# Loads of the turned expert rows divided along d instead of along the rows j

## Chip, cores and metric

One core of one Trainium2 chip. The metric is the device time of one execution in microseconds; the median of three runs is given. The profile is one further execution of the same program.

## The reference

A two-layer trunk over 256 context and 512 latent tokens with D = 1024, all in float32. Layer 0 mixes tokens by bidirectional gated linear attention (GLA), layer 1 by differential softmax attention; after each comes a PEER channel mixer: 128 x 128 = 16384 experts per layer, each one row of `peer_u` and one of `peer_v` (1024 numbers each). Every token picks 16 experts for each of 8 heads:

```
        best_s, best_j = lax.top_k(cand_s, PEER_TOPK)
        idx = jnp.take_along_axis(cand_i, best_j, axis=-1)
        ue = jnp.take(u, idx, axis=0)
        ve = jnp.take(v, idx, axis=0)
        act = jax.nn.gelu(jnp.einsum('cd,chkd->chk', xc, ue).astype(jnp.float32), approximate=False)
```

The change concerns only how the rows `u` are brought into a form from which single rows can be fetched.

## The kernel before

`build` (line 148 on) runs the program as a list of stages. All engines meet between two stages, and SyncE (SP) waits for its transfers before it comes to the meeting. The stages, in order: `modulation`; `norm`; `gla`; `project_out`; `norm`; `product_keys`; `peer` for layer 0, then `norm`, `attention`, `project_out`, `norm`, `product_keys`, `peer` for layer 1, and a last `norm`.

`peer` works on some token tiles densely, and on others by fetching single rows. The dense part needs `peer_u` with d on the partitions, so the input lies in DRAM as `peer_u[layer][j][p][c][i]` (j, i: the two halves of the expert's number, d = 128 c + p): for one j and one p the eight c and 128 i are 4 KB in one piece. The sparse part fetches whole rows of 1024 numbers by an indirect DMA from `u_rows[layer]`, a second DRAM tensor that the kernel fills itself, beside the stages ahead of `peer`. This is the work of `RowTurner` (line 321).

A **turning unit** is four rows j (a quad, `QUAD = 4`) and one half of c: 1 MB. There are 64 units for each layer (`TURN_UNITS`). For each unit:

- `load(queue, n)` (line 333) issues four DMAs on SP's queue, each 256 KB, into one of the buffers `inside[s]` (128 partitions x 2048 numbers). Partition 32 r + p' holds row j = 4 quad + r at d within the chunk = 32 a + p'; the free axis is (a, c, i).
- `turn(dve, n)` (line 346) waits on VectorE for all four loads (line 351) and for the stores that still read the halves of `outside` (line 354), and makes four 32 x 32 block transposes (line 355) into two `outside` halves.
- `follow(queue, n)` (line 359) waits on SP for the transposes, issues two stores of 512 KB to `u_rows` (line 365), and then the load of unit n + len(inside) (line 368), which so comes behind those two stores in the queue.
- `begin` (line 342) issues the loads of the first len(inside) units; `land` (line 370) waits for the last stores.

All these DMAs, and every load of weights in these stages, go through the one queue of SP, in the order in which they are issued. The units are spread like this:

| stage | units | buffers inside / outside halves | where the turns stand on VectorE |
|---|---|---|---|
| `modulation` (line 376) | 10 (`TURNED_EARLY[0]`) | 2 / 4 | all in a row; four `w_mod` loads of 2 MB (`ModTiles.load`, line 301) in between on the queue |
| `gla` (line 517 on; turner in line 586) | 54 | 2 / 2 | 6 ahead of the heads (`BEFORE`, line 967), then per head 6 in the backward half (line 915) and 6 in the forward half (line 946) |
| `project_out`, layer 0 (line 991 on) | 14 (`TURNED_EARLY[1]`) | 4 / 4 | 1 or 2 ahead of each of eight output chunks (line 1037); eight weight loads of 512 KB (lines 1009, 1014) |
| `attention` (turner in line 1084) | 40 | 2 / 4 | 8 ahead of the heads (line 1340), then 4 per head (line 1324) |
| `project_out`, layer 1 | 10 (`TURNED_LATE`) | 4 / 4 | as above |

In `gla` the heads also take 32 `w_mod` tiles of 512 KB, two at the start and then eight per head in the backward half (line 628), 2 MB of `gla_w_qkg` and 1 MB of `gla_w_v` per head; at its end SP reloads `hidden` (3 MB, line 639), whose place the turning buffers take in this stage. In `attention` a head takes 1.5 MB of `diff_w_in` (line 1098). At the start of `gla` the constants come in lines 605 to 613: `gla_w_lo` to 128 partitions, `ones_row` to one partition, `gla_w_alpha` to 33 partitions.

Of the kernel before, what the change touches and what calls it, by code (L numbers as in the profile page):

```python
# [50 lines left out]
QUAD = 4  # L51
# [235 lines left out]
class ModTiles:  # L287
# [10 lines left out]
    def load(self, sp, n, slot):  # L298

        sp.wait_ge(self.used, n + 1)  # L300
        sp.dma_start(self.w[slot].rearrange("p m c n -> p m (c n)"),
                     self.B.a["w_mod"][ds(self.first + n * self.per, self.per)].rearrange("m p c n -> p m (c n)")
                     ).then_inc(self.w_in[slot], 16)
# [17 lines left out]
class RowTurner:  # L321
# [11 lines left out]
    def load(self, queue, n):  # L333

        s = n % len(self.inside)
        quad, half = divmod(self.first + n, 2)
        for r in (0, 2, 1, 3):
            queue.dma_start(self.inside[s][32 * r:32 * r + 32, :].rearrange("p (a n) -> p a n", a=4),
                            self.src[QUAD * quad + r, :, 4 * half:4 * half + 4, :].rearrange("(a p) c i -> p a (c i)", a=4)
                            ).then_inc(self.loaded[s], 16)  # L340

    def begin(self, queue):
# [1736 lines left out]
```

## Time and profile before

| what | us |
|---|---|
| median of 3 runs | 5217.56 (5213.93 to 5222.57) |
| the profiled execution's own time | 5214.52 |
| its span, from first to last instruction | 5212.7 |
| TensorE busy | 4361.0 (84%) |
| VectorE busy | 3454.1 (66%) |
| GpSimd busy | 1825.8 (35%) |
| ScalarE busy | 1212.6 (23%) |

The span stands on its own axis: `modulation` takes it up to 105, `gla` lies from 141 to 893, `project_out` of layer 0 from 893 to 1002, `attention` from 3078 to 3596, `project_out` of layer 1 from 3596 to 3681; the two `peer` stages and the norms fill the rest. DMA share is the mean busy share of the core's 16 DMA engines; it may read a little over 1.00 where packets overlap. A packet is what one DMA engine moves for one contiguous piece. "Idle before" is the time that an engine stood still directly ahead of an instruction, with what ended it.

### The profile page before, as it was taken

To read this page: it belongs to the slowest core of one execution; us is meant where nothing else is said; L and a number is where in the kernel's file an instruction comes from. 1 tells how busy PE (TensorE), PEld (TensorE's weight loads), DVE (VectorE), ACT (ScalarE), POOL (GpSimd) and SP (SyncE) were. 2 spreads that over 40 slices of the span, in tenths; PEclk is the share of its full clock that TensorE was granted. 3 is DMA by queue.
4 is the path that set the end of the run, shared out by engine and by line. 5 is a ranking of instruction groups with operands and counts; after the bars stand their busy time and mean duration, and the time that the engine had idled before them with its cause. 6 is when DMAs were issued, how large, how long until landed. Compare 5 with 4: busy or idle time off the path is not lost. (4 is left out here: it accounts for less than half of the span.)

```text
span 5212.7 us, 54609 instructions
## 1 busy us (share of the span) xinstructions
PE 4361.0 (84%) x18847; PEld 2971.3 (57%) x18847; DVE 3454.1 (66%) x7226; ACT 1212.6 (23%) x2191; POOL 1825.8 (35%) x1652
## 2 busy tenths in 40 slices
PE   5799985793887799999999957886737777999997
PEld 4476764483555466666666625553433435666665
DVE  2256665468988877776777745675588775666665
ACT  0223321110343311111111112331212332222222
POOL 0021112022666655554555500000126774343441
PEclk9899978897999899999999979997868889999999
DMA  7577764612899999999999946667318999999995
GB/s 251 188 226 210 224 191 137 223 62 94 328 374 346 332 374 359 356 358 343 369 356 359 350 129 187 193 167 203 125 65 313 339 336 359 356 355 357 356 358 196
DMA packets 514294, 1407.95 MB, mean 270 GB/s; under 512 B 45661, under 2 KB 128605, under 8 KB 509183
## 3 DMA queue, kind: packets, MB, share of 16 engines
q1 hardware_dynamic: 329726, 733.60, 43.3%
q0 software_dynamic: 184320, 671.17, 34.0%
q8 instruction: 141, 2.31, 0.2%
q14 instruction: 107, 0.87, 0.0%
HBM read 1226.33 MB, written 178.26 MB: 269 GB/s over the span
## 5 line engine op out<-in xcount | busy, mean ns | idle before, releaser
L1623 POOL DMA_INDIRECT expert_rows<-u_rows,peer_arena x640 | 893.1, 1395 | 1311.3 <-DVE expert_rows L1897 1049.2
L1668 PE MATMUL ps<-part_arena,peer_part_arena 128*128 128x384 f32 (+1 forms) x4096 | 1034.7, 335 | 29.5 <-DVE peer_part_arena L1940 27.6
L1897 DVE SCALAR_TENSOR_TENSOR expert_rows<-expert_rows,mixer_in 128x1024 f32<-128x1024 f32 x640 | 759.9, 1220 | 125.0 <-DMA expert_rows<-u_rows,peer_arena 121.8
L1640 PE MATMUL ps<-expert_rows,peer_arena 128*128 128x512 f32 x1024 | 540.3, 680 | 329.8 <-DVE peer_arena L1905 327.5
L1630 POOL DMA_INDIRECT expert_rows<-in_peer_v,peer_arena x640 | 729.4, 1140 | 195.1 <-issue 186.0
L1668 PEld LDWEIGHTS ps<-part_arena,peer_part_arena 128*128 128x128 f32 x4096 | 698.4, 189 | 92.4 <-issue 77.6
L1677 PE MATMUL ps<-best,peer_arena 128*128 128x512 f32 x1540 | 685.3, 592 | 0.0
L1668 PE MATMUL ps<-mixer_in_parts,peer_part_arena 128*128 128x384 f32 (+1 forms) x2048 | 632.9, 309 | 0.0
L1640 PEld LDWEIGHTS ps<-expert_rows,peer_arena 128*128 128x128 f32 x1024 | 212.4, 217 | 602.4 <-issue 311.7
L1924 DVE SCALAR_TENSOR_TENSOR peer_arena<-expert_rows,peer_arena 128x1024 f32<-128x1024 f32 x381 | 489.4, 1285 | 30.5 <-DVE peer_arena L1924 2.3
L1450 POOL TENSOR_TENSOR part_arena<-peer_arena,part_arena 128x1024 fp32r<-128x1024 f32 x32 | 76.4, 2390 | 1077.8 <-ACT part_arena L1427 1077.8
L1677 PEld LDWEIGHTS ps<-best,peer_arena 128*128 128x128 f32 x1540 | 285.0, 189 | 296.0 <-issue 296.0
L1994 DVE TENSOR_TENSOR peer_arena<-peer_arena 128x384 f32<-128x384 f32 (+1 forms) x256 | 125.5, 490 | 489.3 <-ACT peer_arena L1806 480.8
L1668 PEld LDWEIGHTS ps<-mixer_in_parts,peer_part_arena 128*128 128x128 f32 x2048 | 386.5, 189 | 60.0 <-issue 60.0
L1940 DVE TENSOR_TENSOR peer_part_arena<-peer_arena,peer_part_arena 128x1024 fp32r<-128x1024 f32 x256 | 313.3, 1224 | 107.6 <-ACT peer_part_arena L1772 107.3
L1743 ACT ACTIVATE peer_arena<-peer_arena 128x2 f32<-128x2 f32 x320 | 65.1, 204 | 1367.4 <-DVE expert_rows L1897 1338.4
L980 POOL TENSOR_TENSOR mixer_arena<-mixer_arena 128x64 f32<-128x64 f32 x168 | 83.8, 499 | 733.0 <-ACT mixer_arena L826 733.0
L355 DVE STREAM_TRANSPOSE mixer_arena<-mixer_arena 128x512 f32<-128x512 f32 x296 | 184.5, 681 | 210.6 <-DMA mixer_arena<-in_peer_u 135.2
L1806 ACT ACTIVATE peer_arena<-ps 128x384 f32<-128x384 f32 (+1 forms) x256 | 111.6, 436 | 876.0 <-PE ps L1668 738.7
L1772 ACT CAST peer_part_arena<-peer_arena 128x1024 fp32r<-128x1024 f32 x256 | 265.7, 1038 | 35.5 <-DMA peer_arena<-in_peer_u 35.5
L1397 PE MATMUL ps<-ffn_in_parts,part_arena 128*128 128x512 f32 (+1 forms) x1152 | 233.6, 362 | 25.1 <-POOL part_arena L1450 25.0
L1677 PE MATMUL ps<-peer_arena 128*128 128x512 f32 x520 | 231.5, 592 | 0.0
(250 smaller groups left out, 6212.9 us busy)
## 6 DMA issues: line engine op xcount, KB each, us to landing
peer_arena<-in_peer_u SPq DMA_DIRECT2D x256, 512.0 KB
best<-in_peer_v SPq DMA_DIRECT2D x154, 512.0 KB
mixer_arena<-in_peer_u SPq DMA_DIRECT2D x296, 256.0 KB, 7.5
u_rows<-mixer_arena SPq DMA_DIRECT2D x148, 512.0 KB, 6.3
hidden<-in_peer_u SPq DMA_DIRECT2D x216, 256.0 KB, 6.3
u_rows<-hidden SPq DMA_DIRECT2D x108, 512.0 KB, 4.8
gates<-peer_arena SPq DMA_DIRECT2D x20, 2048.0 KB
peer_arena<-in_peer_v SPq DMA_DIRECT2D x52, 512.0 KB
```

The source lines that it names most:

```text
L355: dve.transpose(self.outside[t][:, b % 2 * 512:b % 2 * 512 + 512], self.inside[s].rearrange("p (a c i) -> p c a i", a=4, i=P)[:, :, :, 32 ...
L1397: mm = pe.matmul(ps[:, Q_BANK[z] + which, 0:m], w[z][:, a, c, :], B.xr[:, b, c, s0:s0 + m], start=at == 0, stop=at == len(todo) - 1)
L1623: pool.indirect_dma_start(u_ring[:, k % U_SLOTS, :], None, u_table, bass.IndirectOffsetOnAxis(u_index[s][:, m:m + 1], 0)).then_inc(u_row_i ...
L1630: pool.indirect_dma_start(v_ring[:, k % V_SLOTS, :], None, v_table, bass.IndirectOffsetOnAxis(v_index[s][:, m:m + 1], 0)).then_inc(v_row_i ...
L1640: mm = pe.matmul(ps[:, 2 + half, :], diag[m % V_SLOTS], v_ring[:, m % V_SLOTS, half * 512:half * 512 + 512], start=m == 0, stop=m == PAIRS ...
L1668: mm = pe.matmul(ps[:, 6, 0:dense_tok], left[j % len(left)][:, c, :], right[:, c, :], start=at == 0, stop=at == len(todo) - 1)
L1677: mm = pe.matmul(ps[:, 2 * n + half, :], wt[j % 2][:, n * P:n * P + P], v[j % BUFS][:, half * 512:half * 512 + 512], start=j == 0, stop=j ...
L1772: act.copy(u_high[j % 2], u[j % BUFS]).then_inc(u_rounded, 1)
L1897: dve.scalar_tensor_tensor(out=rows, in0=rows, scalar=1.0, in1=B.x[:, :, rows_at + s * P:rows_at + s * P + P], op0=ALU.mult, op1=ALU.mult, ...
L1924: dve.scalar_tensor_tensor(out=to, in0=rows, scalar=w, in1=to, op0=ALU.mult, op1=ALU.add).then_inc(y_ok, 1)
L1940: dve.tensor_tensor(u_low[j % BUFS], u[j % BUFS], u_high[j % 2].bitcast(F32), ALU.subtract).then_inc(u_split, 1)
L1994: dve.tensor_tensor(wt[j % 2].rearrange("p (n t) -> p n t", t=TG), gelu[j % 2].rearrange("p (n t) -> p n t", t=TG), g[j // QUAD % 2][:, :, ...
```

## The change

`RowTurner.load` still issues four DMAs of 256 KB per unit into the same buffer, and every number comes to the same place. Before, DMA r moved one row j to 32 partitions, four pieces of 2 KB each. After, DMA a moves one quarter of d of all four rows: one piece of 2 KB to each of the 128 partitions. In DRAM the source of one DMA is now 4 rows (512 KB apart) x 32 pieces (4 KB apart) x 2 KB; it was 32 x 4 pieces within one row.

```diff
         s = n % len(self.inside)
         quad, half = divmod(self.first + n, 2)
-        for r in (0, 2, 1, 3):
-            queue.dma_start(self.inside[s][32 * r:32 * r + 32, :].rearrange("p (a n) -> p a n", a=4),
-                            self.src[QUAD * quad + r, :, 4 * half:4 * half + 4, :].rearrange("(a p) c i -> p a (c i)", a=4)
+        for a in range(4):
+            queue.dma_start(self.inside[s][:, 512 * a:512 * a + 512],
+                            self.src[QUAD * quad:QUAD * quad + QUAD, 32 * a:32 * a + 32, 4 * half:4 * half + 4, :
+                                     ].rearrange("r p c i -> r p (c i)")
                             ).then_inc(self.loaded[s], 16)
```

## Rows read from the trace of the kernel before

**Rows 1.** The five stages with turning units, busy time by engine (windows)

```profile
core 0: us, PE busy (x) PEld busy (x) DVE busy (x) ACT busy (x) POOL busy (x), PEclk, DMA share, GB/s
13.00:105.00 92.00, 55.06 (x256) 54.83 (x256) 24.98 (x41) 0.22 (x1) 0.00 (x0) 1.00 1.01 320
141.00:893.00 752.00, 636.24 (x2952) 469.52 (x2952) 411.27 (x792) 187.61 (x285) 126.67 (x336) 0.89 0.67 198
893.00:1002.00 109.00, 90.02 (x256) 51.74 (x256) 43.65 (x73) 0.14 (x1) 0.00 (x0) 0.92 1.00 308
3078.00:3596.00 518.00, 392.11 (x1744) 244.17 (x1744) 311.52 (x527) 142.32 (x273) 0.00 (x0) 0.89 0.66 188
3596.00:3681.00 85.00, 63.42 (x128) 25.98 (x128) 30.52 (x49) 0.31 (x1) 0.00 (x0) 0.89 1.01 296
```

**Rows 2.** What VectorE waited for at the transposes, line 355, whole span

```profile
  DMA mixer_arena<-in_peer_u: 135.2, 21
  DMA u_rows<-hidden: 77.7, 28
  DMA u_rows<-mixer_arena: 74.6, 17
```

**Rows 3.** Narrow windows: unit loads alone, weight loads alone, nearly only stores

```profile
26.00:32.00 6.00, 6.00 (x29) 6.00 (x30) 1.44 (x3) 0.00 (x0) 0.00 (x0) 1.00 1.06 224
14.00:22.00 8.00, 1.69 (x8) 1.72 (x9) 0.00 (x0) 0.00 (x0) 0.00 (x0) 1.00 1.00 399
984.00:992.00 8.00, 7.71 (x27) 5.05 (x27) 3.60 (x7) 0.00 (x0) 0.00 (x0) 1.00 1.02 392
```

**Rows 4.** DMA view of 893 to 1002: 92 DMAs (56 loads, 28 stores, 8 weights)

```profile
DMA packets 16834, 33.58 MB, mean 308 GB/s; under 512 B 1472, under 2 KB 1472, under 8 KB 16832
```

**Rows 5.** DMA view of 141 to 145, start of `gla`

```profile
DMA packets 220, 0.75 MB, mean 188 GB/s; under 512 B 28, under 2 KB 156, under 8 KB 190
...
mixer_arena<-in_gla_w_alpha SPq DMA_DIRECT2D x1, 132.0 KB
mixer_arena<-in_gla_w_lo SPq DMA_DIRECT2D x1, 128.0 KB
mixer_arena<-in_ones_row SPq DMA_DIRECT2D x1, 3.0 KB
```

**Rows 6.** VectorE in the eight units ahead of attention's heads (timeline)

```profile
3108.21 2.49 DVE L355 STREAM_TRANSPOSE mixer_arena<-mixer_arena 128x512 f32<-128x512 f32 x4 [5.55 <-DMA mixer_arena<-in_peer_u]
...
3141.25 1.31 DVE L355 STREAM_TRANSPOSE mixer_arena<-mixer_arena 128x512 f32<-128x512 f32 x2 [3.90 <-DMA mixer_arena<-in_peer_u]
```

**Rows 7.** SP's queue: issues at the start of `gla` and of `attention` (timeline)

```profile
145.68 9.22 SPq L338 DMA_DIRECT2D hidden<-in_peer_u  x8
...
3081.08 4.04 SPq L338 DMA_DIRECT2D mixer_arena<-in_peer_u  x8
3097.19 1.57 SPq L365 DMA_DIRECT2D u_rows<-mixer_arena  x2
```

**Rows 8.** VectorE's transposes in `gla`: a forward step, then head 2's backward half

```profile
468.58 2.52 DVE L355 STREAM_TRANSPOSE hidden<-hidden 128x512 f32<-128x512 f32 x4
484.45 1.89 DVE L355 STREAM_TRANSPOSE hidden<-hidden 128x512 f32<-128x512 f32 x3
...
571.45 2.48 DVE L355 STREAM_TRANSPOSE hidden<-hidden 128x512 f32<-128x512 f32 x4
...
625.77 1.90 DVE L355 STREAM_TRANSPOSE hidden<-hidden 128x512 f32<-128x512 f32 x3
```

**Rows 9.** Last turn of `gla` and first issue of the stage after (timeline)

```profile
856.19 2.48 DVE L355 STREAM_TRANSPOSE hidden<-hidden 128x512 f32<-128x512 f32 x4
...
892.92 0.83 SPq L1009 DMA_DIRECT2D mixer_arena<-in_gla_w_out  x2
```

**Rows 10.** Attention: two transposes four units apart in the heads (timeline)

```profile
3232.74 2.49 DVE L355 STREAM_TRANSPOSE mixer_arena<-mixer_arena 128x512 f32<-128x512 f32 x4
...
3286.96 2.50 DVE L355 STREAM_TRANSPOSE mixer_arena<-mixer_arena 128x512 f32<-128x512 f32 x4
...
3572.58 2.48 DVE L355 STREAM_TRANSPOSE mixer_arena<-mixer_arena 128x512 f32<-128x512 f32 x4
```

## The prediction, made before the changed kernel was built

> **What bounds the kernel now.** I looked first at the five stages that hold turning units [rows 1]. In three of them, `modulation` and both `project_out`, the DMA share is 1.00 or 1.01: the 16 DMA engines never rest, and these stages last as long as their transfers. In `gla` and `attention` the share is 0.67 and 0.66 and TensorE is busy 636 of 752 us and 392 of 518 us, so on the whole compute sets the pace there, with stretches that wait for turning. VectorE's waits at line 355 show how much: 135.2 us for loads, 77.7 and 74.6 us for stores that stand in the same queue behind loads [rows 2]. The change touches nothing in the `peer` stages.
>
> Next, what a load costs. While only unit loads run, the engines are full (1.06) and move 224 GB/s; with weight loads to 128 partitions it is 399 GB/s, with stores from 128 partitions 392 GB/s [rows 3]. So a load to 32 partitions moves 14.0 GB/s per engine where a transfer over 128 moves 24.9. Together, in steady flow, a unit (1.049 MB in, 1.049 MB out) takes 6.61 us: five units between the two rows of [rows 6], 33.04/5.
>
> Then, over how many engines a DMA is divided. In `project_out` 92 DMAs leave 1472 packets under 512 B, which is 92 x 16: each engine that takes part posts one small completion packet [rows 4]. At the start of `gla` three DMAs have ended, and the count is 28, not 48 [rows 5]. One went to 128 partitions (16), one to a single partition (1), so that the one of 33 partitions left 11: 33 divides by 11, and by nothing larger up to 16. I read this as: a DMA is divided along its outermost dimension, into the largest number of equal parts up to 16.
>
> **The change, part by part.** DMAs per unit (four), bytes and pieces (512 of 2 KB) stay, so SP's issues stay at 0.5 to 0.6 us each where it isn't held (4.04 us for eight [rows 7]); the order of the four costs nothing, since `turn` waits for all. Taken away is the 32-partition destination. Added is a source whose outermost dimension counts 4 (rows j) against 128 partitions at the destination; before it was 32 against 32. The step I take, and the one no row shows directly, is that both sides must be cut at the same places along their outermost dimensions: 4 and 128 allow four parts. Then a unit's load runs on 4 engines, 256 KB each, and 12 stand idle.
>
> What it costs. Lower bound: each of the four moves at the 24.9 GB/s of an undisturbed engine, 1.049 MB/(4 x 24.9) = 10.5 us. Upper bound: each moves at the 14.0 GB/s of pure unit loads, 18.7 us; this would be so if engines disturb each other in pairs as they do now. Between these I take the load's part of the steady cadence, 6.61 - 2.67 (a store at 392 GB/s) = 3.94 us, 266 GB/s or 16.6 per engine, which gives 15.8 us; it is the row nearest to a full queue in which loads and stores follow each other. The stores are divided over 16, but those four engines also have their 2.67 us. A unit so costs the four engines U = 18.5 us (13.2 to 21.4) instead of 6.61. The queue is worked off in order, so the next stores and weights wait behind it.
>
> The page "SBUF — State Buffer" of the Trainium skill (Door 1: The DMA port swizzle) says that partitions 0 to 63 reach only the ports that 0 to 31 reach, eight of 16; the trace agrees as to 32 partitions (224 against 399 GB/s). By it engines 0 and 1 here would share ports, as would 2 and 3, which would give the upper bound's +1420 instead of +1049.
>
> Stage by stage:
> - `modulation`: bound by transfers, 10 units x (18.5 - 6.6) = +119 us (+66 to +148).
> - `project_out`, 14 and 10 units: +167 (+92 to +207) and +119 (+66 to +148). TensorE's 90 and 63 us there are covered.
> - `attention`: four units in the heads take 54.2 us of compute (3232.74 to 3286.96 [rows 10]); the four engines want 4 x 18.5 + 3.9 (1.57 MB of weights at 399 GB/s) = 78. So the queue sets the whole stage: 40 x 18.5 + 34 (13.4 MB of other loads at 399) + 24 (about 2 until the first byte, 22 from the last turn at 3572.58 [rows 10] to the end) = 798 against 518: +280. Lower bound +75, mostly the first eight units at 6.6 more each, as 4 x 13.2 + 3.9 = 56.7 is nearly covered by 54.2; upper 40 x 21.4 + 58 = 914: +396.
> - `gla`: a forward unit has 15.9 us of compute (468.58 to 484.45), six backward ones 54.3 us (571.45 to 625.77) [rows 8]; U is over both. So 54 x 18.5 + 80 (31.8 MB of weights and constants at 399 GB/s) + 37 from the last turn to the next stage [rows 9] = 1116 against 752: +364. The reload of `hidden` lies under the last head's finish, as now. Lower bound, where forward units still cover 13.2: the first six +40, and in each head's backward half, where two units are loaded ahead, some 78 us instead of 54, +96 over four heads, less what compute between them hides: +120. Upper: 54 x 21.4 + 117 = 1273, +521.
>
> Sum: 119 + 167 + 119 + 280 + 364 = +1049 us; bounds +419 and +1420. Against the profiled execution's own 5214.5 this is 6264, which I round to 6265; the median of the runs is 3 us above it. A time can be told from no change here from about 0.2%, 10 us.
>
> TensorE's granted clock is 0.89 of its full 2.4 GHz in both mixers' stages [rows 1], so mostly the higher of its two levels. With longer waits between its matmuls it may be granted 1.2 GHz more often; I cost that at nothing, as the queue would hide it.
>
> **What is late next.** In `gla` VectorE stands at line 351 in front of the chain of a head (the state update and the sum behind the turn), so TensorE and ScalarE wait through it; SP, held while four engines' queues are full (9.2 us for eight loads already [rows 7]), issues stores and weights later.
>
> **The rivals.**
> - *All 16 engines stay, and loads reach 128 partitions at the full rate.* For it: 399 GB/s on weight loads to 128 partitions, against 224 [rows 3]; nothing else differs at the destination. Against: the count of 11 [rows 5]. A unit then takes 1.049/399 + 2.67 = 5.3 us, 1.3 less. `modulation` -13, the `project_out` of layer 1 -13, that of layer 0 -14 (TensorE's 90 of 109 us lie close below), attention's first eight -10, `gla` -35 (six at the start, and some 20 backward units in which VectorE now waits 77.7 us for stores [rows 2]): -85, 5130. It decides at the point whether the source's 4 limits the division. "SBUF — State Buffer" of the Trainium skill has the rule by which it would go so: bandwidth goes by the ports that the partitions reach, 16 for 128.
> - *Four engines, with nothing in each other's way:* 24.9 GB/s each, +419, 5634. For it: two engines work in different partitions at any moment, and may fall out of step.
> - *Four engines, in pairs on the same part of SBUF:* 14.0 GB/s each, +1420, 6634. For it: in pure loads they stay at 224 GB/s over 6 us without drifting apart [rows 3].
> - *All 16 engines, but bound by short pieces out of DRAM:* 5215. Against: stores move the same 2 KB pieces at 392 GB/s.
>
> "DMA: Bandwidth & Descriptors" of the Trainium skill (Why a DMA increments its semaphore by 16 and not by 1) states the division as the largest number up to 16 that divides the outermost counts of both sides, which here is 4; the 11 of [rows 5] agrees with it, and no run so far shows two unequal sides.
>
> Against four engines speaks only that the step from one side's count to both sides' is argued and not seen.
>
> **How the numbers follow.** Forecast (four engines, a rate near 16.6 GB/s): 0.35. Four engines undisturbed: 0.27. In pairs: 0.25. Sixteen engines at the full rate: 0.11. Sixteen and no gain: 0.02. The time is that of the likeliest, 6265. The range has to hold the three four-engine cases, 5634 to 6634, with some room at both ends for mis-sized covers in `gla` and for lockstep: 5600 to 6700. The case at 5130 stays outside. Slower by over 0.2%: 0.87; within: 0.02; faster: 0.11.
>
> **What would show it right or wrong.** Right: in a window that holds unit loads alone, a DMA share near 0.25 and 56 to 100 GB/s; in `project_out` of layer 0 the small packets fall from 1472 to 56 x 4 + 36 x 16 = 800; VectorE's turns in attention's first eight units stand 13 to 21 us apart instead of 6.61; its wait at line 355 goes from 287 us to over 800; the stages of [rows 1] grow as above and the `peer` stages keep their length. Wrong: small packets still at 1472, or loads at 400 GB/s with share 1. If the count is 800 and the time still near 5215, then my belief that the queue is worked off in order is wrong.

## The result, and the profile after

The changed kernel takes 5655.4 us (median of 4 runs, 5653.4 to 5662.3) against 5215.8 (5213.3 to 5222.6, 4 runs) for the kernel before, run on the same chip: ratio 1.084, 95% interval 1.082 to 1.086, or +440 us. Forecast were +1049; the case of four undisturbed engines stood at +419. The profiled execution took 5662.3 us, with a span of 5660.5.

The first view is again that of windows over the stages that hold turning units, with one narrow window of unit loads alone at its end. They answer to [rows 1] and [rows 3].

```profile
core 0: us, PE busy (x) PEld busy (x) DVE busy (x) ACT busy (x) POOL busy (x), PEclk, DMA share, GB/s
13.00:170.00 157.00, 55.07 (x256) 54.84 (x256) 24.98 (x41) 0.21 (x1) 0.00 (x0) 1.00 0.53 187
207.00:1102.00 895.00, 660.88 (x2952) 485.69 (x2952) 407.53 (x792) 187.57 (x285) 129.15 (x336) 0.83 0.47 166
1102.00:1303.00 201.00, 98.36 (x256) 57.62 (x256) 43.06 (x72) 0.00 (x0) 0.00 (x0) 0.73 0.47 167
3380.00:3974.00 594.00, 393.87 (x1744) 247.04 (x1744) 312.21 (x527) 142.85 (x273) 0.00 (x0) 0.84 0.45 164
3974.00:4126.00 152.00, 72.29 (x125) 29.69 (x126) 29.58 (x47) 0.00 (x0) 0.00 (x0) 0.70 0.47 164
28.00:34.00 6.00, 6.00 (x29) 6.00 (x30) 0.00 (x0) 0.00 (x0) 0.00 (x0) 1.00 0.26 101
```

The last line decides both of the prediction's disputed steps. The DMA share is 0.26, four engines of 16, so the division into four is right. They move 101 GB/s, 25.2 each and not the 16.6 that I took: that is the pace of an undisturbed engine (24.9 in [rows 3]).

The DMA view of `project_out` of layer 0 answers to [rows 4]:

```profile
DMA packets 16161, 33.57 MB, mean 161 GB/s; under 512 B 800, under 2 KB 800, under 8 KB 16160
```

800 small packets are 56 x 4 + 36 x 16, the number forecast. VectorE's timeline in the eight units ahead of attention's heads answers to [rows 6], the later two lines to [rows 10], and the waits at the transposes (now line 356) to [rows 2]:

```profile
3427.52 2.49 DVE L356 STREAM_TRANSPOSE mixer_arena<-mixer_arena 128x512 f32<-128x512 f32 x4 [10.68 <-DMA mixer_arena<-in_peer_u]
...
3493.37 2.49 DVE L356 STREAM_TRANSPOSE mixer_arena<-mixer_arena 128x512 f32<-128x512 f32 x4 [10.68 <-DMA mixer_arena<-in_peer_u]
...
3639.11 2.49 DVE L356 STREAM_TRANSPOSE mixer_arena<-mixer_arena 128x512 f32<-128x512 f32 x4
...
3697.56 2.49 DVE L356 STREAM_TRANSPOSE mixer_arena<-mixer_arena 128x512 f32<-128x512 f32 x4
```

```profile
  DMA mixer_arena<-in_peer_u: 362.4, 36
  DMA u_rows<-hidden: 232.7, 31
  DMA u_rows<-mixer_arena: 215.1, 18
```

Five units lie between the first two lines, 65.85 us, so a unit costs 13.17 us where it cost 6.61: 10.4 for its load at 101 GB/s and 2.7 for its store. Four units of a head then take 58.45 us, where compute alone took 54.2 [rows 10]. The waits are 810 us, against 287.5 before. In `gla` the backward half of head 2, again from its first unit to its seventh [rows 8], and the first unit of the next head's:

```profile
729.23 2.48 DVE L356 STREAM_TRANSPOSE hidden<-hidden 128x512 f32<-128x512 f32 x4
...
813.40 2.49 DVE L356 STREAM_TRANSPOSE hidden<-hidden 128x512 f32<-128x512 f32 x4 [5.44 <-DMA u_rows<-hidden]
...
907.88 2.48 DVE L356 STREAM_TRANSPOSE hidden<-hidden 128x512 f32<-128x512 f32 x4
```

That half takes 84.2 us; it took 54.3.

Where the time went, each stage measured from the first issue of its own loads on SP's queue to that of the next stage's (the start of `gla` stands for the end of `modulation`):

| stage | before, us | after, us | difference | forecast | its lower bound |
|---|---|---|---|---|---|
| `modulation` | 141.3 | 206.9 | +65.6 | +119 | +66 |
| `gla` | 751.6 | 894.9 | +143.2 | +364 | +120 |
| `project_out`, layer 0 | 153.5 | 248.1 | +94.6 | +167 | +92 |
| `peer`, layer 0 | 2031.3 | 2030.4 | -0.9 | 0 | 0 |
| `attention` | 517.0 | 594.2 | +77.2 | +280 | +75 |
| `project_out`, layer 1 | 118.0 | 187.2 | +69.1 | +119 | +66 |
| rest, `peer` of layer 1 | 1500.0 | 1498.9 | -1.1 | 0 | 0 |

The differences add up to +447.8, the growth of the span (5212.7 to 5660.5).

### The profile page after: what moved, and what is told of

Same layout as the page of the kernel before. It is cut to its first block and busy times, and to the rows that moved or that the text cites. A ratio compares the mean times of both kernels' runs of the same rounds, so it can differ in the third digit from the quotient of the medians.

```text
span 5660.5 us, 54609 instructions
## 1 busy us (share of the span) xinstructions
PE 4397.7 (78%) x18847; PEld 2996.8 (53%) x18847; DVE 3450.9 (61%) x7226; ACT 1212.3 (21%) x2191; POOL 1824.7 (32%) x1652
## 5 line engine op out<-in xcount | busy, mean ns | idle before, releaser
L1028 PE MATMUL ps<-mixer_arena 128*128 128x512 f32 (+1 forms) x384 | 172.2, 615 | 181.7 <-DMA mixer_arena<-in_gla_w_out 92.5
L310 PE MATMUL ps<-cond,mixer_arena 128*128 128x2 f32 x768 | 142.7, 319 | 174.6 <-DMA mixer_arena<-in_w_mod 174.6
L356 DVE STREAM_TRANSPOSE hidden<-hidden 128x512 f32<-128x512 f32 x216 | 134.5, 679 | 232.8 <-DMA u_rows<-hidden 232.7
```

Of the source, the lines that this page charges most:

```text
L310: mm = pe.matmul(self.out[:, at + m, :], self.w[slot][:, m, c, :], self.B.cond[:, c, :], start=c == 0, stop=c == C - 1)
L356: dve.transpose(self.outside[t][:, b % 2 * 512:b % 2 * 512 + 512], self.inside[s].rearrange("p (a c i) -> p c a i", a=4, i=P)[:, :, :, 32 ...
L1028: mm = pe.matmul(B.ps[:, 2 * s + which, 0:m], w[s][:, c, :], mixed[:, c, s0 - t_first:s0 - t_first + m], start=c == 0, stop=c == C - 1)
```

## The experiments

Two theories were open. A: a DMA is cut into as many parts as both sides' outermost counts allow, here four, and four engines that walk over all partitions don't disturb each other. B: the loss comes from something else in the changed shape, the pieces or the 128 partitions. Beside them stood the question why loads to 32 partitions are slow, as the change was to end that.

**Transfers alone.** x1_parts does none of the reference's work; it is eleven phases of DMAs with 2 KB pieces, one after the other.

```
a  as before: 32 partitions, source rows (r, 32 p, a)        16 engines
b  R[:, 512n:..] <- u[n, :, 0:4, :]  "p c i -> p (c i)"      16 engines
c  as changed: source "r p c i -> r p (c i)", 4 rows          4 engines
d  the same, 2 rows to 64 partitions                          2 engines
e  R[0:4, ..], f  R[0:16:4, ..]: 4 rows, each engine stays in one partition
g  partitions 0 to 63, h  32 to 95                            16 engines
i  loads and stores in turn on one queue; j  on two queues
k  loads to partitions 0 to 63 and 64 to 127 on a queue each
```

> This kernel does none of the reference's work: it runs eleven phases of transfers alone, one after the other, and writes zeros. 2 KB pieces throughout. Theory (a load is divided over the largest number up to 16 that divides both outermost counts; an engine that is alone at its part of SBUF moves a piece in 84 ns, and engines that write to the same group of partitions share it): a, 32 partitions, 16 engines: 224 GB/s, pieces near 150 ns. b, 128 partitions, one row of j each, 16 engines: 399 GB/s, 84 ns. c, 4 rows x 32 pieces to 128 partitions: 4 engines, 100 GB/s. d, 2 rows x 32 to 64 partitions: 2 engines, 50 GB/s. e, four engines, one partition each, partitions 0 to 3: if four neighbouring partitions share one way in, 25 to 27 GB/s in all, pieces near 300 ns; f, the same to partitions 0, 4, 8, 12: 100 GB/s. g, partitions 0 to 63: 224 GB/s, h, partitions 32 to 95: 399 GB/s. i, loads to 32 partitions and stores in turn in one queue: above 290 GB/s, the mean of the two alone; j, the same loads and stores from two queues: 380 GB/s. k, loads to the lower 64 partitions from one queue and to the upper 64 from another: 380 GB/s. Rival (2 KB pieces out of rows 512 KB apart are slow in DRAM, and the number of engines has nothing to do with it): b as slow as a, e as fast as f and c, and c's engine share near 1.

The windows of phases a to k, in that order:

```profile
core 0: us, DVE busy (x) POOL busy (x), PEclk, DMA share, GB/s
14.00:28.00 14.00, 0.00 (x0) 0.00 (x0) 1.00 1.07 231
36.00:44.00 8.00, 0.00 (x0) 0.00 (x0) 1.00 0.93 346
50.00:68.00 18.00, 0.00 (x0) 0.00 (x0) 1.00 0.25 98
72.00:90.00 18.00, 0.00 (x0) 0.00 (x0) 1.00 0.13 51
97.00:107.00 10.00, 0.00 (x0) 0.00 (x0) 1.00 0.27 27
117.00:121.00 4.00, 0.00 (x0) 0.00 (x0) 1.00 0.21 70
126.00:137.00 11.00, 0.00 (x0) 0.00 (x0) 1.00 1.06 209
144.00:151.00 7.00, 0.00 (x0) 0.00 (x0) 1.00 0.82 277
158.00:178.00 20.00, 0.00 (x0) 0.00 (x0) 1.00 1.02 326
185.00:203.00 18.00, 0.00 (x0) 0.00 (x0) 1.00 1.06 387
209.00:218.00 9.00, 0.00 (x0) 0.00 (x0) 1.00 1.06 313
```

GB/s over the busy engines (16 x share) gives one engine's pace. As changed (c) it is 98/4 = 24.5, and with two engines (d) 51/2.1 = 24.5, so nothing is in their way. As before (a) it is 231/17 = 13.5. Phases g and h tell why: 64 partitions from 0 stay at 209/17 = 12.3, while 64 partitions from 32, just as many, run at 277/13.1 = 21. It is the place and not the number, though h stays below the 399 GB/s named for it, as b does (346 at share 0.93, or 23.3 each). Phase e, four engines in four neighbouring partitions, falls to 27/4.3 = 6.3 each; f, four partitions apart, has 70/3.4 = 20.8. Loads and stores in turn on one queue (i) move 326 GB/s and on two queues (j) 387, as named. Phase k was named at 380 GB/s and moves 313: loads to both halves of the partitions at once are faster than a's 231, but don't run at the full rate.

**Which partitions share.** x7_pairs, also without the reference's work, took pairs of partitions, and engines that stay or walk:

```
a  partitions 0, 1    b  0, 4    c  0, 32    d  0, 64     (2 engines, each stays)
e  2 engines, each walks over its own 32 partitions of 0 to 63
f  4 engines, each over its own 32 of 128    g  0, 32, 64, 96 (4 engines stay)
```

> None of the reference's work: seven phases of 2 KB loads by two or four engines, and zeros written. Question: why four engines were not in each other's way in the change. Theory A (partitions p and p + 32 share a way in, with room for one engine; the engines of the change pass through it at different moments): engines that stay on one partition each: a, partitions 0 and 1, and c, partitions 0 and 32, take about 150 ns a piece; b, 0 and 4, and d, 0 and 64, take 84 ns; g, four engines on 0, 32, 64, 96, again about 150. Engines that walk through 32 partitions each, e with two and f with four: 84 ns. Theory B (two engines on one way in are not too many, only the four of the earlier phase e are): a and c 84 ns.

```profile
core 0: us, DVE busy (x) POOL busy (x), PEclk, DMA share, GB/s
13.00:20.00 7.00, 0.00 (x0) 0.00 (x0) 1.00 0.13 25
27.00:31.00 4.00, 0.00 (x0) 0.00 (x0) 1.00 0.08 29
34.00:41.00 7.00, 0.00 (x0) 0.00 (x0) 1.00 0.13 25
47.00:51.00 4.00, 0.00 (x0) 0.00 (x0) 1.00 0.09 36
60.00:94.00 34.00, 0.00 (x0) 0.00 (x0) 1.00 0.13 51
105.00:138.00 33.00, 0.00 (x0) 0.00 (x0) 1.00 0.26 101
142.00:149.00 7.00, 0.00 (x0) 0.00 (x0) 1.00 0.26 54
```

Two engines that stay in partitions 0 and 32, or 0 and 1, are busy throughout and get 25 GB/s together, half their pace. In 0 and 64, or 0 and 4, they are done sooner, at 36/1.44 = 25 and 29/1.28 = 23 each. Four that stay in 0, 32, 64 and 96 get 54/4.2 = 13 each, so the two pairs halve each other again. But the walkers of e and f, which pass through partitions p and p + 32 too, keep 51 and 101 GB/s: 25 each. "SBUF — State Buffer" of the Trainium skill (Door 1: The DMA port swizzle) says that p and p + 32 come to one port, and p + 64 to another; the 25 against 36 GB/s agree. The prediction's step from this to the change, that engines 0 and 1 would share ports and so give the upper bound, is what the walkers refute. Why they never meet is open: two walkers collide only while they stand in partitions of one port at the same instant, and I suppose that once one has fallen behind they keep that distance. No run moves the distance.

**The change's destination with 16 engines.** x2_one_row keeps the 128 partitions and makes the source's outermost count 128. The bytes are the same, but the sparse part's rows of `peer_u` come out permuted.

```
for r in range(4):
    queue.dma_start(self.inside[s][:, 512 * r:512 * r + 512],
        self.src[QUAD * quad + r, :, 4 * half:4 * half + 4, :].rearrange("p c i -> p (c i)"))
```

> Each load takes 128 pieces of one row j to 128 partitions (d in its natural order), so that both outermost counts are 128; the bytes, pieces and DMAs are those of the change, the rows of u that the sparse part fetches are permuted. Theory (division by the source's outermost 4 made the change slow): 16 small packets per load, a unit takes 5.3 us in steady flow, about 85 us less than before, 5130. Rival (the four rows' distance in DRAM, or 2 KB pieces, set the rate): about 5215, no better than before.

It took 5160.0 us (5153.7 to 5168.4, 4 runs), ratio 0.990 (0.9875 to 0.9919). A window with unit loads alone:

```profile
24.00:28.00 4.00, 4.00 (x21) 4.00 (x20) 0.00 (x0) 0.00 (x0) 0.00 (x0) 1.00 1.05 388
```

So 128 partitions on 16 engines move 388 GB/s, against 224 [rows 3], and the kernel gets faster. The change's 128 partitions are no loss; the whole of it comes from the four parts. Its stages fell by 11.2 (`modulation`), 10.7 (`gla`), 10.5 and 14.2 (`project_out`) and 11.3 us (`attention`). My rival's sum for 16 engines gave -13, -35, -14, -13 and -10: only `gla` was over-valued.

**Eight engines, and two.** x3_eight_rows gives the source eight rows (wrong rows for the sparse part, the same bytes), x4_two_rows gives it two.

```
x3: self.src[2 * QUAD * (quad // 2):... + 2 * QUAD, 16 d, ...]  "r p c i -> r p (c i)"
x4: for r in (0, 2): for a in range(4):
        self.inside[s][32 * r:32 * r + 64, 512 * a:...] <- self.src[.. + r:.. + r + 2, 32 d, ...]
```

> Each load takes 16 pieces of each of 8 rows j to 128 partitions (wrong rows for the sparse part, same bytes and pieces). Theory: 8 engines, 84 ns per piece, load 5.3 us, unit 8.0 us, against 6.6 before and 13.2 with four: about 5310. If engines then disturb each other in pairs (14 GB/s each), unit 12 us and about 5560. Rival (far rows in DRAM cost time, with eight more than with four): above 5655.

> Each load takes 32 pieces of each of 2 rows to 64 partitions, so eight loads of 128 KB per unit. Theory: 2 engines, load 21.1 us per unit, unit 23.7 us, every stage with turning bound by the queue: +171 in modulation, +239 and +171 in the output projections, +489 in attention, +645 in GLA, about 6930. Rival (distance of rows in DRAM): fewer rows per load, no slower than the change, at most 5655.

They took 5290.7 and 6919.3 us, one run each, where 5310 and 6930 were named. The stages of x4 grew by 167.7 (`modulation`), 642.0 (`gla`), 241.8 and 167.6 (`project_out`) and 491.1 us (`attention`), each within 4 us of what was named for it. VectorE's turns ahead of attention's heads, first with eight engines, five units apart, then with two, next to each other:

```profile
3172.67 2.49 DVE L356 STREAM_TRANSPOSE mixer_arena<-mixer_arena 128x512 f32<-128x512 f32 x4 [5.32 <-DMA mixer_arena<-in_peer_u]
...
3211.76 2.49 DVE L356 STREAM_TRANSPOSE mixer_arena<-mixer_arena 128x512 f32<-128x512 f32 x4 [5.33 <-DMA mixer_arena<-in_peer_u]
```

```profile
4253.35 2.49 DVE L357 STREAM_TRANSPOSE mixer_arena<-mixer_arena 128x512 f32<-128x512 f32 x4 [21.38 <-DMA mixer_arena<-in_peer_u]
4277.23 2.49 DVE L357 STREAM_TRANSPOSE mixer_arena<-mixer_arena 128x512 f32<-128x512 f32 x4 [21.39 <-DMA mixer_arena<-in_peer_u]
```

The law behind the four runs is 1.049 MB/(k x 25.2) for the load plus 2.7 for the store:

| parts k | worked out | measured, us per unit | kernel, us |
|---|---|---|---|
| 2 | 23.5 | 23.88 | 6919 |
| 4, the change | 13.1 | 13.17 | 5655 |
| 8 | 7.9 | 7.82 | 5291 |
| 16, 128 partitions | 5.3 | 5.84 | 5160 |
| 16, 32 partitions (before) | | 6.61 | 5216 |

With 2, 4 and 8 parts it fits within 0.4 us. With 16 the measured unit is 0.5 us longer; no run shows why.

**How much of the cost is pairing, with 16 engines.** x9_row_order is the kernel before with its rows loaded in the order 0, 1, 2, 3, so that neighbours in the queue, partitions 0 to 31 and 32 to 63, share ports. x6_interleaved puts one of the next unit's four loads between the current unit's two stores, and the other three behind them.

```
x9: for r in range(4):                       (before: for r in (0, 2, 1, 3))
x6: if x and more: self.load(queue, n + len(self.inside), (0,))     ahead of the second store
    ... if more: self.load(queue, n + len(self.inside), (2, 1, 3))  behind it
```

> The kernel before, with the four loads of a unit in the order 0, 1, 2, 3 instead of 0, 2, 1, 3, so that the loads to partitions 0 to 31 and 32 to 63 follow each other. Theory (0 to 31 and 32 to 63 share their ways in, 0 to 31 and 64 to 95 don't; where engines pass from one load to the next at different moments this costs a little): 5215 to 5235. Rival (the order doesn't matter as each load alone already fills its ways in): 5215.

> One queue as before the change, the order alone altered: the first load of the next unit goes between the two stores, the other three behind. Theory: a little more of the load time lies beside stores: unit 6.3 instead of 6.6 us, 5190 to 5205. Rival: no change, 5215.

x9 took 5241.9 us (5235.1 to 5248.2), ratio 1.0046 (1.0031 to 1.0062): a price above the range named. x6 took 5197.4 (10 runs), ratio 0.997 (0.9959 to 0.9981), as named. In the eight units ahead of attention's heads, again over five units, one takes 7.12 us in x9 and 6.02 in x6, where it took 6.61. Who runs beside whom is worth 0.3 to 0.5%, in both directions.

**Loads on a queue of their own.** x8_act_queue is x6 with the loads of `modulation` and `project_out` issued by ScalarE, which has little to do there; x5_loads_on_pool is the kernel before with all loads issued by GpSimd.

```
x8: def scalar(act):
        turner.begin(act)
        turner.reload_all(act)     # waits for turned >= 4n + 4, then load(n + 2)
x5: "gpsimd": turner.all_loads     # in every stage; in gla inside GpSimd's own program
```

> As the interleaved order (the first load of the next unit between the two stores) in GLA and attention; in modulation and both output projections, where ScalarE has next to nothing to do, the loads go out from ScalarE's queue and the stores and weights from SP's. In the kernel of transfers alone loads and stores from two queues moved 354 GB/s, in one queue in turn 301. Theory (loads beside stores leave room at the way into the 32 partitions): modulation 92 us becomes about 84, the projections lose about 15 and 8 us, 5165 to 5180 in all, faster than the interleaved order alone (5197). Rival (it is the order on one queue that counts, not what is beside what): 5197.

> The loads as before the change (one row to 32 partitions, 16 engines), but issued from GpSimd's queue; the stores stay on SP's. Theory (engines that load to the same 32 partitions share the way in; while half of an engine's pieces are stores, it leaves room): loads and stores flow together, a unit takes about 5.3 us instead of 6.6, and weights and stores no longer wait behind loads: 5130. Rival (the cost lies in each load packet itself, whatever is beside it): 6.6 us per unit stays, but weights come earlier: 5190 to 5215.

x8 took 5185.6 us (5182.2 to 5195.3, 5 runs), ratio 0.9941 (0.9927 to 0.9955), faster than x6 (the intervals don't meet) and than both kernels of this case, with the same output rows, but just outside the 5165 to 5180 named: layer 0's `project_out` gained 7 us and not 15. The 354 and 301 GB/s in its expectation are phases j and i over windows that take in their ends (185 to 205 has 356, 160 to 180 has 301). Its transfers moved 340 GB/s over `modulation`, against 320 in [rows 1]:

```profile
13.00:98.00 85.00, 54.91 (x256) 54.76 (x256) 25.63 (x42) 0.37 (x2) 0.00 (x0) 1.00 1.02 340
```

x5 missed its 5130 and the rival's 5190 to 5215 too: 5241.6 us, ratio 1.0051 (1.0033 to 1.0069). A unit ahead of attention's heads took 6.28 us, so two queues alone don't bring it to 5.3. `gla` alone lost 23 us. The issues, by the groups of instructions on GpSimd in that stage:

```profile
L341 POOL DMA_DIRECT2D hidden<-in_peer_u x216 | 118.2, 554 | 375.2 <-DVE hidden L358 326.1 <-SPq L233 47.6 <-issue 1.5
```

216 issues keep GpSimd busy for 118 us. That this is what delayed `gla` is likely and not shown by itself.

**The change's shape from GpSimd's queue.** x10_four_on_pool issues the changed loads on GpSimd in all stages but `gla`, which is as in x6. The question was whether such loads lie on the same four engines each time, as on SP's queue, or on four others.

> The loads as in the change (4 rows x 32 pieces to 128 partitions), but issued from GpSimd's queue in modulation, both output projections and attention; GLA keeps loads of one row to 32 partitions from SP's queue, in the interleaved order. Theory A (the division into four comes with the loads' shape whoever issues them, but GpSimd's queue gives each next load another four engines, so that the four loads of a unit lie on all 16): unit about 5.3 us, modulation about 12 us shorter than before the change, the projections 15 and 13, attention 10, in all about 5165. Theory B (GpSimd's queue uses the same four engines each time, as SP's): these stages as in the change, +66, +95, +69, +77 us, about 5520.

It took 5253.3 us (5248.2 to 5269.0), ratio 1.0069 (1.0049 to 1.0088), neither number. The DMA view of 13 to 114:

```profile
DMA packets 17688, 27.99 MB, mean 277 GB/s; under 512 B 8564, under 2 KB 8596, under 8 KB 17686
```

In its window of 13 to 98 the DMA share is 1.03 at 278 GB/s, where the change had 0.53 over the stage: GpSimd's loads keep all 16 engines busy. Whether one load is cut into 16 or each next load takes another four engines, as theory A has it, that share can't tell. The counts of GpSimd's queue speak for the second; first x10's over 13 to 114, then x5's over 13 to 105 (packets, MB, share of 16 engines' span):

```profile
q0 software_dynamic: 10356, 10.07, 45.7%
q0 software_dynamic: 3050, 9.96, 40.8%
```

Both are about 38 loads' bytes, so that a load leaves some 270 packets in x10 and 80 in x5. The 190 more are small ones, close to 12 x 16, which would fit 12 engines that have no share of the load. And after four such loads have been issued 0.7 us apart in attention's heads (from 3224.44), the trace's packet records have 4, 6, 10, 13 and 16 data packets in flight at 3227.1, 3227.7, 3228.1, 3228.5 and 3229.9; after the four of x5 that begin at 3217.96 it is 8 at 3220.0 and 16 at 3221.0. So the division into four parts seems to hold on this queue too, with the next load's parts on other engines. That is an inference: the records name no engine, and no run issues one such load alone.

It didn't give the 5.3 us per unit of theory A: ahead of attention's heads a unit took 6.87 us, and the four stages lost 12, 11, 9 and 21 us against the kernel before. The small packets, 8564 where so many bytes took some 1000 before, may have a part in that; no run shows it.

## Why the prediction was right in direction and wrong in size

- *A DMA is cut along the outermost dimension into the largest number of equal parts that both sides allow, up to 16.* Right: share 0.26, 800 small packets, and 2, 4, 8 and 16 parts as the source's outermost count was set to 2, 4, 8 and 128. "DMA: Bandwidth & Descriptors" of the Trainium skill (Why a DMA increments its semaphore by 16 and not by 1) states it so, and these runs agree for SP's queue.
- *An engine's load rate of 16.6 GB/s, so U = 18.5 us.* This is the step that failed. It measured 25.2 GB/s and U = 13.17, at the lower bound of 13.2. I had taken the rate from the steady cadence of before, "the row nearest to a full queue in which loads and stores follow each other". But that cadence contains the pairs' loss of 16 engines on 32 partitions, the very thing that the change takes away; the row was near in its queue and far in its cause. Four engines, each in its own 32 partitions and walking, resemble the full-rate rows (399 and 392 GB/s), and those gave the bound that came true.
- *The three stages bound by transfers*, at the lower bound: 10, 14 and 10 units x 6.6 give +66, +92 and +66; measured +65.6, +94.6 and +69.1. Here the term was mis-sized by U alone.
- *`attention`.* With U = 18.5 I had the queue setting the whole stage, +280. At 13.17 compute covers it nearly, as the lower bound had it (56.7 us against 54.2): measured +77.2, of which 49.5 in the first eight units.
- *`gla`.* Measured +143.2 against a lower bound of +120. Up to the first unit of head 0's backward half (265.3 before, 371.0 after, less the 65.6 by which the stage began later) it lost 40 us, as the bound said. Of the rest I had 96 for four backward halves, less 16 "what compute between them hides"; measured are 103. The half of head 2 took 84.2 us, not 78, so it lost 29.9; the forward half that follows gave 3.2 back (the step between the two heads' first units went from 152.0 to 178.7 us).
- *The clock.* TensorE was granted 0.73 and 0.70 in the two `project_out` and 0.83 in `gla`, where it had 0.92, 0.89 and 0.89 of 2.4 GHz, so it ran more at the lower of its two levels, 1.2 GHz, while it waited more. I costed this at nothing, and the transfer-bound stages bear that out: they grew by their units' 6.6 us and some 3 us beyond at most. For `gla`'s 23 us above the bound it may have a share: TensorE's busy time there rose from 636 to 661 us for the same 2952 matmuls. No run holds the clock apart, so the cause of the 23 us stays open.
- *The peer stages* keep their length, within 1.1 us.
- *The rivals.* Four engines undisturbed (5634) is what happened, at 5655, with the 23 us of `gla` as most of the difference. Pairs (6634) fell with x7's walkers. Sixteen engines at full rate (5130) is not this change; x2 built it and got 5160.

## What to carry to other kernels

Ahead of the partitions that a DMA reaches comes the number of parts that it can be cut into: both sides' outermost counts should be divisible by 16, and one written "4 rows x 32" moves 101 GB/s on SP's queue where 16 parts move 388. Count the small packets of a window, or take its DMA share, and this is seen at once. When a cost's term is bounded from both sides, take the row that shares the cause, not the one that shares the surroundings: the cadence I took carried the loss that the change removes.

## What the runs showed of the hardware that I had not expected

- Two engines staying in partitions p and p + 32 halve each other (25 GB/s together), while two walking over the same 64 partitions reach 51.
- Loads that SP's queue puts on four engines, at a DMA share of 0.53 over `modulation`, keep all 16 busy from GpSimd's (1.03), with 8564 small packets where some 1000 do otherwise.
- Loads to the lower and the upper half of the partitions, on a queue each, move 313 GB/s (x1_parts, phase k), not the 380 named; loads and stores on two queues move 387.
